# Both token groups in three joint phases a layer, tokens streamed from DRAM, the context MLP inside the latent attention

**Trace summary.** One profiled execution on the slowest core, in us unless ns is written; L12 is line 12 of the kernel. 1 busy time (PEld: TensorE's weight loads), 2 busy tenths in 40 slices (PEclk: granted clock), 3 DMA queues, 4 the chain that ended last, 5 costly groups with the idle time before them and its releaser, 6 DMA issues.

```text
span 3826.4 us, 57697 instructions; the slowest of 8 cores (3777.7 to 3826.4 us)
## 1 busy us (share of the span) xinstructions
PE 2994.7 (78%) x17332; PEld 1662.3 (43%) x17445; DVE 1898.5 (50%) x3687; ACT 2099.7 (55%) x3561; POOL 800.4 (21%) x908
## 2 busy tenths in 40 slices
PE   0357599989999978677767899998456799656899
PEld 0223233335666643222222466666222578222678
DVE  3245433446848637622222696682233783323782
ACT  0146699944626426577777364460355661674660
POOL 0022000002424433000000153340200342400341
PEclk9868799988999988777777999999677899756899
DMA  4767423213575779200000267656831355901455
GB/s 67 146 80 78 59 41 45 34 23 43 65 76 71 77 65 81 34 1 1 1 1 5 37 75 68 78 64 115 120 50 23 45 64 54 99 12 23 56 61 90
DMA packets 499636, 213.04 MB, mean 56 GB/s; under 512 B 292280, under 2 KB 492936, under 8 KB 499336
## 3 DMA queue, kind: packets, MB, share of 16 engines
q0 software_dynamic: 481536, 178.28, 42.4%
q1 hardware_dynamic: 17800, 31.06, 2.4%
HBM read 371.84 MB, written 15.73 MB: 101 GB/s over the span
## 4 chain that ended last, share of the span: by engine, by line
PE 51%; DVE 15%; issue 13%; ACT 12%; DMA 7%; POOL 2%; DVEq 0%; SPq 0%; ACTq 0%; POOLq 0%
PE psall L675 32%; PE psall L804 7%; PE psall L819 5%; DVE zt L1262 5%; PE psall L735 3%; ACT PT L957 2%; ACT PT L959 2%; ACT rl L971 2%; DVE zt L1264 1%; DVE PT L1203 1%; DVE fF L1249 1%; DMA xst<-xs 1%; DMA ring<-w_mod 1%; ACT L943 1%; DVE tF L1145 1%
## 5 line engine op out<-in xcount | busy, mean ns | idle before, releaser
L675 PE MATMUL psall<-h,ring 128*128 128x258 bf16 (+2 forms) x7040 | 980.6, 298 | 19.9 <-ACT h L993 13.5
L675 PEld LDWEIGHTS psall<-h,ring 128*128 128x128 bf16 x7040 | 668.5, 98 | 332.5 <-issue 87.4
L1001 ACT ACTIVATE zt<-psall,cwT 128x341 f32<-128x341 f32 (+2 forms) x880 | 531.1, 604 | 392.8 <-POOL actT L1344 226.8
L957 ACT ACTIVATE PT<-psall,negB 128x1024 bf16<-128x1024 f32 (+1 forms) x544 | 527.6, 1037 | 121.0 <-PE psall L804 108.8
L1264 DVE SCALAR_TENSOR_TENSOR zt<-psall,cwT,zt 128x341 f32<-128x341 f32 (+2 forms) x880 | 473.3, 538 | 92.9 <-DVE zt L1262 1.8
L819 PE MATMUL psall<-PT,VA 128*128 128x512 bf16 (+3 forms) x1420 | 456.5, 385 | 37.5 <-DVE PT L1203 31.5
L1262 DVE SCALAR_TENSOR_TENSOR zt<-psall,cwT,zt 128x341 f32<-128x341 f32 (+2 forms) x880 | 466.3, 530 | 36.2 <-ACT zt L1001 32.0
L1344 POOL TENSOR_TENSOR actT<-zt,zt 128x341 bf16<-128x341 f32 (+2 forms) x440 | 369.4, 839 | 526.3 <-ACT zt L1008 356.8
L675 PE MATMUL psall<-actT,ring 128*128 128x341 bf16 (+2 forms) x3520 | 465.1, 294 | 6.1 <-ACT fB L980 4.3
L675 PEld LDWEIGHTS psall<-actT,ring 128*128 128x128 bf16 x3520 | 342.6, 98 | 122.0 <-issue 3.6
L804 PE MATMUL psall<-QA,KT 128*128 128x512 bf16 (+3 forms) x704 | 235.0, 400 | 113.9 <-DVE KT L1195 42.0
(11 more groups left out here) (157 smaller groups left out, 2749.8 us busy)
## 6 DMA issues: line engine op xcount, KB each, us to landing
ring<-w_up POOLq DMA_DIRECT2D x132, 512.0 KB, 8.8
ring<-w_down POOLq DMA_DIRECT2D x48, 704.0 KB, 10.2
ring<-w_mod POOLq DMA_DIRECT2D x24, 1024.0 KB, 11.4
ring<-w_in_even POOLq DMA_DIRECT2D x12, 1024.0 KB, 16.5
ring<-w_in_odd POOLq DMA_DIRECT2D x96, 128.0 KB, 10.4
xst<-xs SPq DMA_DIRECT2D x16, 512.0 KB, 3.6
ys<-xst SPq DMA_DIRECT2D x16, 512.0 KB, 2.8
ring<-w_in_even POOLq DMA_DIRECT2D x48, 128.0 KB, 6.9
```

The lines of the kernel that those rows point to most:

```text
L675: last = mm(out, lhsT=l, rhs=r, start=(i == 0), stop=(i == len(pairs) - 1))
L957: ac(out=pt[:, :, c0:c0 + ncol], in_=psall[:, b0:b0 + 2, c0:c0 + ncol], func=AF.Exp, bias=nb, scale=0.125).then_inc(*sg["a_x"].mark(s["g"]))
L1001: ac(out=b["zt"][s["x"] % 7][:, 0:ln], in_=bank5(s["m"])[:, 1:1 + ln], func=AF.Identity, bias=cwT[:, st.L, 3, jc:jc + 1], scale=cwT[:, st. ...
```

**Old kernel.**

| what | value |
|---|---|
| time, median of 3 runs | 3828.94 us (3824.74 to 3829.36) |
| profiled execution | 3827.89 us, span of its slowest core 3826.4 us |
| spans of the 8 cores | 3777.7 to 3826.4 us |
| mean granted TensorE clock, slowest core | 0.867 |
| TensorE busy | 2994.7 us (78%) |
| ScalarE busy | 2099.7 us (55%) |
| VectorE busy | 1898.5 us (50%) |
| GpSimd busy | 800.4 us (21%) |
| chain that ended last | PE 51%, DVE 15%, issue 13%, ACT 12%, DMA 7% |
| DMA packets | 499636, of them 292280 under 512 B |
| load of `xst` from `xs`, 512 KB, issue to landing | 3.6 us |

**Reference program.**

```python
def adaln(x, shift, scale):
    return rms_norm(x) * (1 + scale) + shift
# even layer
z = h @ w_in                      # 1024 -> 1792: q (8 heads x 64), k, v (2 x 64), u_b, v_b (512 each)
q, k = rms_norm(q, q_gain), rms_norm(k, k_gain)        # rotary for latent tokens
attn = dense_block_attention(q, k_all, v_all)          # latent: 2048 own keys + 512 cached ones
gate = chunk_spatial_gate(gelu(u_b), gelu(v_b), v_gain, w_s, b_s)
out = concatenate([attn, gate]) @ w_out
# odd layer: 1024 -> 1536 (16 q heads, 4 kv heads), latent: window of +-128 keys + 512 cached ones, a sink in the softmax
# both layers
x = x + mod[2] * out
z = adaln(x, mod[3], mod[4]) @ w_up                    # 1024 -> 5632
zc = conv_b + sum(zp[:, i:i + t] * conv_w[i] for i in range(3))
a, g = split(zc)
x = x + mod[5] * ((a * silu(g)) @ w_down)              # 2816 -> 1024
```

**Modification.** Both groups go through a layer together, in three phases with a barrier after each. Phase 1: input projections of both groups by blocks of 512 tokens, context first; the next block's normalisation, layer 0's modulation from its fifth block on, and the context's attention are woven between the projections of the latent blocks. Phase 2: the latent attention, with the context's output projection and MLP (and layer 1's modulation) woven in as a filler, at a fixed rate per attention step. Phase 3: the latent output projection and the MLP in two halves.

Tokens no longer stay in SBUF: their versions lie in DRAM, already transposed by the host, and tiles of 128 channels x 512 tokens are loaded and stored on the sync queue wherever they are normalised or added to. The normalisation works in place on such tiles. In attention two heads run at a time, one on rows 0 to 63 and the other on rows 64 to 127 of the array, and one exponential takes both (128 x 1024). The denominators go through DMAs: a row of each head is spread over 128 partitions, inverted there, written to DRAM and read back broadcast; VectorE and GpSimd then scale one head each. In the odd layer two key blocks of the window share a step where they fit. Scalars of rotary and weights are prepared on the host or kept in 64 columns; weights arrive in contiguous rows per partition, the input projection's once a layer for both groups. The context's MLP uses Tanh for the silu, with half the gate.

```diff
+def merge(main, filler, rate):
+    debt = 0.0
+    for cost in main:
+        yield cost
+        debt += cost * rate
+        while filler is not None and debt > 0:
+            f = next(filler, None)
+            if f is None:
+                filler = None
+            else:
+                debt -= f
+                yield f
+    if filler is not None:
+        yield from filler
...
+    def units(st):
+        out = []
+        if st.S:
+            for rg in range(4):
+                for c in range(st.NQC):
+                    sl = [[(16 + t, 0, 512, 0, False, False)] for t in range(4)]
+                    if st.even:
+                        sl += [[(kb, 0, 512, 0, False, False)] for kb in range(16)]
+                    else:
...
+                            sl.append(ps)
+                    out.append(dict(st=st, c=c, q0=rg * 512, slots=sl))
+        else:
+            for i in range(4):
+                for c in range(st.NQC):
+                    out.append(dict(st=st, c=c, q0=i * 256, slots=[[(2 * i, 0, 256, 0, False, False), (2 * i + 1, 0, 256, 256, False, False)]]))
+        return out
...
+    def attention(st, sring, ssize, aring, asize, npt, lag):
+        L, grp = st.L, st.grp
+        pend = []
+        later = []
+        clock = 0
...
+        for u in units(st):
+            u["n"] = o.num("unit")
+            ns = len(u["slots"])
+            for i, sl in enumerate(u["slots"]):
+                g = o.num("att")
+                p, pf = o.tile(sring, ssize, ("a_x", g))
+                x, xf = o.tile(f"PT{grp}{L}", npt, ("p_pv", g))
+                it = dict(g=g, u=u, st=st, sl=sl, first=i == 0, last=i == ns - 1, p=p, pf=pf, x=x, xf=xf, sring=sring)
+                o.add("at1", **it)
+                pend.append(it)
+                clock += 1
+                emit_later()
+                while len(pend) > 1:
+                    emit_pv(pend.pop(0))
+                yield 1.0
...
+    def wout(st, ph, lds, wring, wsize, bring, bsize):
+        ads = []
+        for blk in range(st.nblk):
+            tiles = []
+            q = o.num("ad")
+            for co in range(KC):
+                n = o.num("wo")
+                x = o.count.get(f"xc{ph}{st.L}", 0)
+                sig = "m_y%d" % (x % XC[ph])
+                key = (st.grp, st.L, "wo", n)
+                x, ev = xload(st, ph, 2 * st.L, co, blk * 512, 512, (sig, key), (AFF[co], (q, "h", co)))
+                ld = o.need(lds[co // 4])
+                ld["done"] = ("p_wo", n)
+                m, mf = o.tile(wring, wsize, ("d_wo", n))
+                o.add("wo", n=n, st=st, ph=ph, blk=blk, co=co, ld=ld, x=x, ev=ev, m=m, mf=mf, wring=wring, sig=sig, key=key)
+                o.stored[(st.grp, 2 * st.L + 1, co, blk)] = (sig, key)
+                tiles.append((x, ("d_wo", n), (sig, key)))
+                yield 1.75
+                for _ in range(4):
+                    if ads and next(ads[0], None) is None:
+                        ads.pop(0)
+            ads.append(ada(st, ph, blk, tiles, 1, bring, bsize, None, q))
+        while ads:
+            c = next(ads[0], None)
+            if c is None:
+                ads.pop(0)
+            else:
+                yield c
...
+    def mlp_down(st, ph, lds, windows, fring, fsize, ring, first=()):
+        for co in range(KC):
+            for wi, (at, ln) in enumerate(windows):
+                n = o.num("dn")
+                cnt = f"{ring}{ph}{st.L}"
+                x = o.count.get(cnt, 0)
+                sig = "m_y%d" % (x % XC[ph]) if ring == "xc" else "m_z%d" % (x % 4)
+                key = (st.grp, st.L, "dn", n)
+                x, ev = xload(st, ph, 2 * st.L + 1, co, at, ln, (sig, key), ring=ring, first=first)
+                first = ()
+                ld = o.need(lds[co])
+                m, mf = o.tile(fring, fsize, ("d_dn", n))
+                ld["done"] = ("p_dn", n)
+                o.add("dn", n=n, st=st, ph=ph, ld=ld, co=co, at=at, ln=ln, o=at - windows[0][0], m=m, mf=mf, z=st.fins[wi], x=x, ev=ev, sig=sig, key=key,
+                      ring=ring, fring=fring)
+                yield 4.8 * ln / 512
...
+    o.add("setup")
+    run(mod_gen(ml[0][0:4], "pair10", 3))
+    for L in range(2):
+        P, S = Stage("P", L), Stage("S", L)
+        o.add("begin1", P=P, S=S, L=L)
+        lds = {}
...
+        blocks = [(P, 0), (P, 1), (S, 0), (S, 1), (S, 2), (S, 3)]
+        def new_ada(i):
+            st, blk = blocks[i]
+            hT, hf = o.tile(f"hT{L}", 2)
+            return hT, ada(st, 1, blk, None, 0, f"ad1{L}", 1, (hT, hf), o.num("ad"), load=2 * L)
+        hT, g = new_ada(0)
+        run(g)
+        mods = mod_gen(ml[0][4:], "pair10", 3) if L == 0 else None
+        patt = attention(P, f"pair1{L}", 3, f"acc1{L}", 1, 2, 1)
+        per, cost = (4, 32.0) if L == 0 else (8, 28.7)
+        for i, (st, blk) in enumerate(blocks):
+            if i + 1 < len(blocks):
+                hT2, g = new_ada(i + 1)
+            else:
+                g = None
...
+            pr = proj(st, blk, lds, hT, rp)
+            if g is not None:
+                pr = merge(pr, g, 0.15)
+            if mods is not None and 1 <= i <= 4:
+                pr = merge(pr, take(mods, 2), 0.2)
+            if i >= 2:
+                pr = merge(pr, take(patt, per) if i < len(blocks) - 1 else patt, 1.1 * per / cost)
+            run(pr)
...
+        o.add("bar", n=o.num("bar"))
+        o.add("begin3", P=P, S=S, L=L)
+        wl = [o.load("wout", L=L, cb=cb) for cb in range(2)]
+        ffn = [{"u": [o.load("up", L=L, u=u) for u in range(FC // 2)], "d": [o.load("down", L=L, co=co) for co in range(KC)]} for _ in range(2)]
+        w = wout(S, 3, wl, f"w3{L}", 2, f"b3{L}", 1)
+        win = [[(0, 341), (341, 341), (682, 341)], [(1023, 342), (1365, 342), (1707, 341)]]
+        run(w)
+        after = ()
+        for sb in range(2):
+            run(mlp_up(S, 3, ffn[sb]["u"], win[sb], f"f3{L}", 5, 7, after=after))
+            run(mlp_down(S, 3, ffn[sb]["d"], win[sb], f"f3{L}", 5, "xc"))
+            after = (("p_dn", o.count["dn"] - 1),)
         o.add("bar", n=o.num("bar"))
     return o
...
+            elif k == "at1":
+                st, u = s["st"], s["u"]
+                b = buf[(st.grp, st.L)]
+                if not st.S:
+                    pe.wait_ge(sg["g_q"], o.kdone[(st.grp, st.L)])
+                    pe.wait_ge(sg["d_q"], o.qdone[(st.grp, st.L)])
+                wait_all(s["pf"])
+                ps = score(s)
+                for kc, c0, ncol, at, lo, hi in s["sl"]:
+                    for hf in range(2):
+                        h0 = 64 * hf
+                        i = mm(ps[:, hf, at:at + ncol], lhsT=b["KT"][h0:h0 + 64, u["c"] // 4, kc * 128:(kc + 1) * 128],
+                               rhs=b["QA"][h0:h0 + 64, u["c"], u["q0"] + c0:u["q0"] + c0 + ncol], start=True, stop=True)
+                i.then_inc(*sg["p_s"].mark(s["g"]))
+            elif k == "at2":
+                st, u = s["st"], s["u"]
+                b = buf[(st.grp, st.L)]
...
+                acc, pt = accum(u), b["PT"][s["x"] % len(b["PT"])]
+                for hf in range(2):
+                    for pi, (kc, c0, ncol, at, lo, hi) in enumerate(s["sl"]):
+                        va = b["VA"][:, kc, u["c"] // 4, hf:hf + 2, :].rearrange("p t d -> p (t d)")
+                        i = mm(acc[:, hf, c0:c0 + ncol], lhsT=va, rhs=pt[:, hf, at:at + ncol],
+                               start=(s["first"] and pi == 0), stop=(s["last"] and pi == len(s["sl"]) - 1))
+                i.then_inc(*sg["p_pv"].mark(s["g"]))
...
+            elif k == "an2":
+                st, u, n = s["st"], s["u"], s["u"]["n"]
+                sp.wait_ge(sg["d_n"], (n, "r"))
+                q(out=r_mid[n, 0:2 * st.nq].rearrange("(p k) -> p k", p=128), in_=buf[(st.grp, st.L)]["rt"][u["as"] % 3][:]).then_inc(*sg["m_d%d" % (n % 3)].mark(n))
+            elif k == "an3":
+                st, u, n = s["st"], s["u"], s["u"]["n"]
+                sp.wait_ge(sg["m_d%d" % (n % 3)], n)
+                wait_all(u["rbf"])
+                src = r_mid[n, 0:2 * st.nq].rearrange("(h n) -> h n", h=2).unsqueeze(1).broadcast_to([2, 64, st.nq])
+                q(out=buf[(st.grp, st.L)]["rb"][u["rb"] % 3][:], in_=src).then_inc(*sg["m_e%d" % (n % 3)].mark(n))
+            elif k == "wo":
+                st, co, t0 = s["st"], s["co"], s["blk"] * 512
+                sp.wait_ge(sg["d_wo"], s["n"])
+                q(out=xver[st.grp][2 * st.L + 1][co * 128:(co + 1) * 128, t0:t0 + 512], in_=buf[(s["ph"], st.L)]["xc"][s["x"] % XC[s["ph"]]][:]).then_inc(*sg[s["sig"]].mark(s["key"]))
+            elif k == "dn":
+                st, co, at, ln = s["st"], s["co"], s["at"], s["ln"]
+                sp.wait_ge(sg["d_dn"], s["n"])
+                q(out=xver[st.grp][2 * st.L + 2][co * 128:(co + 1) * 128, at:at + ln], in_=xtile(s)[:, 0:ln]).then_inc(*sg[s["sig"]].mark(s["key"]))
...
-    for grp in ("S", "P"):
...
```

(99 more changed lines are left out.)

1913 lines of the change are left out of this document (880 added, 1033 removed).

**Effect.** The edit cost 9.9% of the run time.

The changed kernel is slower: its time is 1.0987 times that of the kernel before (95% interval 1.093 to 1.1044). Executions in which the cores of one die ran at a lower clock than those of the other are left out of this ratio; the two that stay took 4193.01 and 4217.92 us, against a median of 3828.28 us before. The profiled execution took 4193.01 us; its slowest core spans 4191.5 us. The forecast was 2870 us.

What follows compares the result with a forecast made beforehand. No single engine was taken to bound the kernel before: its stages run in turn, each held by a different engine. 3829 - 120 - 380 - 170 - 80 - 190 - 60 + 40 = 2869 us; predicted 2870, range 2680 to 3130.

Steps and rivals of the forecast that it cites:

- the time of a merged phase: Latent attention with context output projection and MLP: 530 us in layer 0, 460 in layer 1, from TensorE's busy time.
- the queue of token loads: Latent output projections: sync queue loads each tile after the previous store, so they go at load pace; 40 us added.
- the idle time of the projections: Latent projections: context attention was to hide there, 250 us of stages for some 60, a gain of 190.
- a case for it, at 3900 us: Merged stages block each other on in-order queues, half-array matmuls not side by side, low clock, token traffic; slower: 0.03.
- 530 and 460 us: Merged attention and MLP phases of layers 0 and 1, for what took 360 + 290 and 520 + 320.
- 516 and 450: TensorE's need in merged phases: layer 0, 242 plus 244 for MLP and some 30 for modulation; layer 1, 450 us.
- 120 and 380: Gains claimed from merging latent attention with context output projection and MLP, in us, for layers 0 and 1.
- halved the scores' 187 us: Latent attention, layer 0: two heads in the array's row halves need half of 187 us; layer 1 saves 85.
- context attention hidden in the latent projections: Projection phases: 250 us of context attention stages would cost some 60, a gain of 190 us.
- 60 us off for weights: Projection stages, DMA engines full: weights in contiguous rows, loaded once for both groups, take 60 us off.
- forecast 60: Start: 230 us shrinks to about 60, as only four modulation blocks come first and nothing is transposed; gain 170.
- forecast 16: Transfers: the store and load between the groups and the last store go, a gain of 80 us.

**Why the prediction was wrong.**

The prediction said faster, 2870 us; the kernel took 4193 us and is slower than the 3828 us before. By parts, 626 us of the miss lie in the phases that merge the latent attention with the context's output projection and MLP (990 us forecast, 1616 measured), 380 in the phases of the latent output projection and MLP (1190 and 1570), 310 in the projection phases (610 and 920) and 25 in the start. Two steps failed above all: the time of a merged phase was taken as what TensorE needs at full clock (the largest miss), and the queue of token loads was priced at 40 us (what made the kernel slower than the one before). The third is the idle time of the projections, taken as free to fill.

The prediction gave "slower" a chance of 3%. It had a case for it, at 3900 us: the merged stages hold each other up on in-order queues, the half-array matmuls do not run side by side, the clock stays low, and token traffic comes on top. The first of these happened in part, the second did not. What carried the kernel past the time before stood elsewhere in its text, as the 40 us.

**The main cause of the slowdown is the order of the sync queue.** Each tile of tokens is loaded from DRAM only after the queue has waited for the addition to the previous tile and stored it. So each step of an output or down projection lasts about a load's landing, an addition and two issues. In one turn of the trace (addition at 1345.61 us, its store issued at 1346.43, the next load at 1346.80, the next addition at 1351.42) that is 5.8 us, while eight matmuls of 512 columns took TensorE about 1.9 us and 22 of 341 columns 3.2 us when the clock was full. With the same loads issued 2 to 6 stores earlier, and nothing else changed, the kernel took 3754 us instead of 4193: 440 us less, and below the 3829 us of the kernel before on the same chip. 385 of them lie in the two phases of the latent output projection and MLP, which went from 790 and 780 to 594 and 591 us, about the time that these stages had taken before the change (600 and 550). The Trainium skill, "DMA: Bandwidth & Descriptors", section "Anatomy of one DMA — SWDGE (gpsimd) path", says that DMA engines do not wait on semaphores and that any such wait is taken by the issuing sequencer ahead of dispatch. The trace agrees: the load's issue at 1346.80 stands 0.37 us behind the store's at 1346.43, which itself waited for the addition of 1345.61, with the DMA engines 44% busy over the output projection.

**The step that failed on this point was a term that was mis-sized.** The prediction saw that loads come only after stores, counted the latent output projections alone, and took 40 us for both layers. From the start of the phase to the first matmul of the MLP the output projection took 196 and 185 us, and 116 and 113 with loads ahead: 80 and 72 us. It left out the down projections: there too a load (4.1 us at the median until it landed, for 170.5 KB, where the kernel before had 3.6 us for 512 KB) is longer than 22 matmuls. The two halves of the even layer took 132 and 130 us, and 80 and 82 with loads ahead, so 100 us for the layer; the odd layer gives the same (131 and 131, and 79 and 81). The second up projection, which follows a slow down projection, lost another 17 and 14 us. The bound was there to be estimated: a queue that issues one load for each addition gives, for 32 + 48 tiles a layer at 3.6 us, 290 us for each layer ahead of any addition; the matmuls of these steps take 32 x 1.9 + 48 x 3.2 = 214 us. A lower clock comes on top. TensorE was granted 0.69 of full speed in the even layer's output projection and 0.86 to 0.88 in its down projections, where it had waited in each step; with loads ahead it had 0.88 and 1.00 there, 0.97 in the whole phase, and its busy time for the same matmuls fell from 592 to 537 us.

**The merging of attention and MLP was worth little.** This is the largest part of the miss, and the step that failed is the overlap. The prediction took TensorE's need, at full clock and without a gap, as the time of the merged phases: 530 and 460 us. They took 816 and 800 us. TensorE's work was sized well: it was busy for 594 us at clock 0.91 and 541 at 0.83, which at full clock is 541 and 449, where the working had 516 and 450. But its clock was not full, and it stood idle for 222 and 259 us. With loads ahead the phases were 805 and 753 us; with attention and MLP one after the other instead of woven, 844 and 847 us. The weaving hid 39 and 94 us, where the prediction counted on 120 and 380 against the stages of the kernel before. The MLP of the context, as a stage of its own, also got slower: with the output projection and modulation 464 us in the even layer, where the kernel before needed 290 without the modulation. A steady stretch of the changed kernel's even layer shows what holds it, one MLP group for about two attention steps:

```profile
901.60 2.11 ACT L1078 ACTIVATE PT<-psall,negB 128x1024 bf16<-128x1024 f32 x2
...
902.85 0.59 PE L946 MATMUL psall<-PT,VA 128*128 128x512 bf16 x2 [0.84 <-ACT PT L1078]
...
903.28 1.89 PE L818 MATMUL psall<-h,ring 128*128 128x512 bf16 x8
...
905.10 0.39 PE L928 MATMUL psall<-QA,KT 64*128 64x512 bf16 x2
...
905.46 0.78 ACT L1085 ACTIVATE zt<-psall,cwT 128x512 f32<-128x512 f32 x1 [1.23 <-DVE actT L1327]
...
906.13 2.11 ACT L1078 ACTIVATE PT<-psall,negB 128x1024 bf16<-128x1024 f32 x2
```

ScalarE takes two exponentials (2.11 us), TensorE waits for them before the matmuls with the values and only then does the MLP's eight matmuls (1.89 us), during which ScalarE runs out of scores; then ScalarE first evacuates the MLP's bank (0.78 us). The turn lasts 4.5 us, in which neither engine is full. With loads ahead, moving the MLP's matmuls ahead of the values' took 55 us from this phase in the even layer, and 13 us in the odd one. In the odd layer of the changed kernel TensorE waits before the values for something else: 92 us for VectorE's masks of the window and 67 us for its copies of the finished sums out of PSUM, against 29 us for exponentials. Leaving out the denominators with their three DMAs took 61 and 68 us. Whether these two changes add up was not tried. After the re-ordering the phases are still 220 and 280 us longer than the forecast (750 and 740 us), and that part stays open.

**Half-array score matmuls: right in kind, short in size.** The prediction halved the scores' 187 us in the even layer to 93; they measured 131. In the odd layer 225 us at clock 0.76 became 94 at 0.83; by the mean clocks of the two phases that is 171 to 78 at full clock, a little more than half off. The halves of a pair start together (3 ns apart), but the next matmul on the full array starts 0.32 us behind them at the earliest, where one pass of 512 columns takes 0.215 us. The Trainium skill, "TensorEngine Tiling (Array Packing)", section "Key Properties", says that a change of tiling mode drains TensorE. In each attention step the kernel changes between halves and the full array, and the extra 0.1 us would fit, but no run here isolates a drain. Nor does a run tell what the shortfall cost. In the even layer's attention alone it can be little, since ScalarE was busy for 332 of 380 us there.

**The joint projections gained nothing on the separate stages.** The prediction took 610 us for the projection phases (context attention hidden in the latent projections, 60 us off for weights); they took 400 and 520 us, more than the 860 us of the separate stages. With loads ahead and the context's attention run behind the projections instead of woven in, they took 22 and 73 us more, so 95 us were hidden, where the forecast had 190. The term that failed is that the engines' idle time in the latent projections was free to fill. In the changed kernel each square of the next block's normalisation is followed on TensorE's in-order queue by the matmul that needs it, and TensorE waits until VectorE or ScalarE, busy with the current block, comes to that square. With loads ahead it stood idle for 79 and 138 us before these matmuls; with them issued two squares later, for 42 and 40 us, and the phases fell from 486 to 444 us (the start included) and from 523 to 411 us. The remainder was not taken apart, and no run shows the 60 us for weights by themselves.

**What was right:** the start shrank from 230 to 85 us (forecast 60), the transfers between the groups went (96 us before, forecast 16), and every compute engine has less work in all.

**What to carry to other kernels.**

A load that shares an in-order queue with stores is only as early as the last wait ahead of it: when data that lay in SBUF is streamed instead, write down for each step which wait the queue passes before it issues the next load, and compare a load's landing plus that chain with the matmuls of one step. Put loads several steps ahead, into tiles that are free. When two streams are woven into one program order, the busy times of the engines give only a floor for the time; what counts is whether each engine, at each point of its queue, waits for something that was asked for several instructions ago or for something only just asked for. Moving an instruction there adds no work: here the re-orderings together (token loads ahead of stores, matmuls over the squares two later, the MLP's matmuls ahead of the values') made the same work take 3543 instead of 4193 us.

**What the runs showed of the hardware.**

- Waits cost twice on TensorE. The same matmuls of a latent output projection and MLP had 592 us of busy time at a mean granted clock of 0.87 when the steps of the output and down projections waited for a load, and 537 us at 0.97 when they did not.
- A phase can wait for landings with the DMA engines 43% busy on average: 90 GB/s with one token load under way at a time, 119 GB/s with several, for the same bytes.
- Two 64-row matmuls on the two row halves start 3 ns apart, and the next matmul on the full array starts 0.32 us behind them at the earliest, against 0.215 us behind a full-array matmul of the same 512 columns.
